# Encoder block on eight cores: later loading of constants and ssm weights, transposes in two steps, attention's tables prepared in the projection

**Profiler page.** The page is one execution under the profiler, slowest core; times in us unless marked ns, Lnnn a source line. Parts: engine busy times, 40 slices in busy tenths (PEclk is TensorE's granted clock), DMA queues, the critical chain, the costliest instruction groups (busy, mean ns, idle before and its releaser), DMA issues.

```text
span 1990.0 us, 30809 instructions; the slowest of 8 cores (1972.2 to 1990.0 us)
## 1 busy us (share of the span) xinstructions
PE 1840.0 (92%) x10280; PEld 920.2 (46%) x10280; DVE 927.7 (47%) x1548; ACT 681.7 (34%) x1178; POOL 379.3 (19%) x406
## 2 busy tenths in 40 slices
PE   5989887788999897999998799999999999999998
PEld 3656454444555553444443344444444444444443
DVE  4776488756788743565552123232322323232212
ACT  3644387756778761000101112121211212121111
POOL 1000233324455442242340000000000000000000
PEclk9988789999999998999999899999999999999999
DMA  8532522465444439677679920120202012020201
GB/s 205 153 118 93 101 89 92 149 123 174 143 143 131 162 123 244 183 210 236 208 169 197 142 95 33 43 85 29 89 11 96 32 43 85 32 85 12 85 1 53
DMA packets 99576, 223.77 MB, mean 112 GB/s; under 512 B 22944, under 2 KB 58272, under 8 KB 92704
## 3 DMA queue, kind: packets, MB, share of 16 engines
q1 hardware_dynamic: 66400, 169.88, 26.0%
q0 software_dynamic: 24480, 28.84, 10.1%
q10 hardware_dynamic: 8544, 23.07, 3.3%
HBM read 174.07 MB, written 76.01 MB: 126 GB/s over the span
## 4 chain that ended last, share of the span: by engine, by line
PE 77%; DVE 6%; DMA 6%; issue 6%; ACT 4%; another core or an unknown queue 1%; SPq 0%; DVEq 0%; POOL 0%; ACTq 0%; POOLq 0%
PE psum L726 15%; PE psum L707 15%; PE psum L712 15%; PE psum L584 9%; PE psum L662 5%; PE psum L648 5%; PE psum L398 3%; DVE arena L1123 3%; DMA arena<-w_fu 2%; PE psum L370 2%; DMA arena<-w_out 1%; PE psum L634 1%; PE psum L540 1%; PE psum L372 1%; DMA arena<-w_in 1%
## 5 line engine op out<-in xcount | busy, mean ns | idle before, releaser
L707 PE MATMUL psum<-arena 128*128 128x512 bf16 x1408 | 334.3, 380 | 8.3 <-DMA arena<-w_fu 5.5
L712 PE MATMUL psum<-arena 128*128 128x512 bf16 x1408 | 333.2, 379 | 0.0
L1328 DVE TENSOR_TENSOR arena<-psum,arena 128x512 bf16<-128x512 f32 x176 | 121.6, 691 | 434.9 <-PE psum L712 419.2
L726 PE MATMUL psum<-arena 128*128 128x512 bf16 x1408 | 309.0, 382 | 10.7 <-DMA arena<-w_fd 10.7
L933 ACT ACTIVATE arena<-psum 128x512 f32<-128x512 f32 x176 | 104.8, 596 | 458.0 <-PE psum L707 456.3
L584 PE MATMUL psum<-arena 128*128 128x512 bf16 x1024 | 237.7, 386 | 23.9 <-ACT arena L864 22.7
L726 PEld LDWEIGHTS psum<-arena 128*128 128x128 bf16 x1408 | 138.3, 98 | 180.1 <-issue 16.1
L712 PEld LDWEIGHTS psum<-arena 128*128 128x128 bf16 x1408 | 138.0, 98 | 166.9 <-issue 1.3
L707 PEld LDWEIGHTS psum<-arena 128*128 128x128 bf16 x1408 | 136.5, 98 | 169.9 <-issue 12.3
L1434 POOL TENSOR_SCALAR arena<-arena 128x1 f32<-128x1 f32 x64 | 12.2, 190 | 885.4 <-ACT arena L941 552.2
L584 PEld LDWEIGHTS psum<-arena 128*128 128x128 bf16 x1024 | 99.4, 99 | 141.0 <-issue 37.9
(11 more groups left out here) (137 smaller groups left out, 2260.2 us busy)
## 6 DMA issues: line engine op xcount, KB each, us to landing
arena<-x SPq DMA_DIRECT2D x64, 512.0 KB, 4.5
arena<-x2s SPq DMA_DIRECT2D x64, 512.0 KB, 4.4
tabs<-arena SPq DMA_DIRECT2D x16, 1024.0 KB, 4.1
arena<-tabs SPq DMA_DIRECT2D x32, 512.0 KB
sgs<-arena ACTq DMA_DIRECT2D x16, 1024.0 KB, 5.5
arena<-sgs SPq DMA_DIRECT2D x16, 1024.0 KB, 8.4
x2s<-arena SPq DMA_DIRECT2D x32, 512.0 KB, 5.3
y<-arena SPq DMA_DIRECT2D x32, 512.0 KB, 2.7
```

Of the source, the lines that this page charges most:

```text
L707: ins = PE.matmul(bank(mo % 2), lhsT=wfg[mo // 4][:, k, ms], rhs=hh[:, k, :], start=k == 0, stop=k == 7)
L712: ins = PE.matmul(bank(2 + mo % 2), lhsT=wfu[mo // 4][:, k, ms], rhs=hh[:, k, :], start=k == 0, stop=k == 7)
L726: ins = PE.matmul(bank(4 + half), lhsT=aT[:, mo, sub * 128:(sub + 1) * 128], rhs=wfd[:, mo, half * 512:(half + 1) * 512], start=mo == 0, s ...
L1328: DV.tensor_tensor(out=aT[:, mo, :], in0=bank(2 + mo % 2), in1=sgf[mo % 2], op=ALU.mult).then_inc(aT_done, 1)
```

**Old kernel.**

- time, median of 3: 1985.12 us (1983.51 to 1990.37)
- profiled execution: 1991.05 us, span 1990.0 us on its slowest core, core 6
- TensorE, VectorE, ScalarE, GpSimd busy over the span: 92%, 47%, 34%, 19%
- first 60 us, queue of SyncE (x, constants): 10.15 MB, 54.5% of 16 engines' time
- first 60 us, queue of GpSimd (weights): 2.62 MB, 30.9% of 16 engines' time
- TensorE busy, 0 to 10, 10 to 20, 20 to 30, 30 to 40 us: 0.96, 2.78, 5.36, 9.15 us
- TensorE busy, 60 to 100, 100 to 150, 150 to 200 us: 38.98, 44.50, 48.40 us
- granted TensorE clock, the same stretches: 1.00, 0.81, 0.81

**Reference program.**

```python
h = rmsnorm(x, norm1_g)
q, k, v, u, g_attn, g_ssm = split(h @ w_in)            # 512, 128, 128, 512, 1024, 1024 columns
attn = windowed_gqa(rope(q), rope(k), v, sink)         # |i-j| <= 128, 8 heads, 2 kv heads
ssm  = bidirectional_s5(u, lambda, dt, B, C, D, w_glu) # 32 groups x 16 channels, 64 complex states
x = x + (sigmoid(g_attn) * (attn @ w_attn_branch) + sigmoid(g_ssm) * (ssm @ w_ssm_branch)) @ w_out
x = x + (silu(h2 @ w_ffn_gate) * (h2 @ w_ffn_up)) @ w_ffn_down     # h2 = rmsnorm(x, norm2_g)
y = rmsnorm(x, norm_f_g)
```

**Modification.** The constants are stored in another order and loaded in two parts: gains, rope values of four tiles and the bf16 identity beside the first tile of x, and the rest behind the fourth. The ssm columns of the weights wait until the fourth tile of x is in. Tile 1's transposes move into the middle of tile 0's matmuls. A block's ssm matmul groups start a step later, with two groups in each of two steps, and its four groups of transposes go two to a step (the last two of a block one step on); in the last block the third and fourth use PSUM banks 5 and 3. PE's wait for X goes from the start of attention to its first output. The coefficients BB1, BB2, CA and CN are worked out in the projection, before the last block's ssm groups, with CT1 loaded at tile 28; BB1 and BB2 lie in the place of B1t and B2t. The exponential of the sink goes behind the last tile.

```diff
-for _n, _w in (("ident", 128), ("rope", 768), ("iota", 256),
-               ("kvals", 17), ("sgn1", 1), ("sgn2", 1), ("g1T", 8), ("g2T", 8), ("sink", 8), ("dcol", 32),
+for _n, _w in (("g1T", 8), ("rope", 768), ("ident", 128), ("iota", 256),
+               ("kvals", 17), ("sgn1", 1), ("sgn2", 1), ("g2T", 8), ("sink", 8), ("dcol", 32),
...
+NC0 = 8 + 4 * 24
...
-            return [(blk, j) for j in ((0, 1) if r == 0 else (8, 9, 10, 11) if r == 7 else (r + 1,))]
+            if r == 0:
+                return [(blk - 1, 10), (blk - 1, 11)] if blk >= 1 else []
+            return [(blk, j) for j in ((0, 1), (2, 3), (4,), (5,), (6,), (7,), (8, 9))[r - 1]]
+
+        def X_bank(blk, j):
+            return (6, 7, 5, 3)[j - 8] if blk == 3 else 6 + j % 2
...
-        BB1 = view(R2 + 49408, [64, 16], F32)
-        BB2 = view(R2 + 53504, [64, 16], F32)
+        BB1, BB2 = B1t, B2t
...
-        Cb = view(R4 + 35712, [32, 16])
+        Cb = view(R2 + 49408, [32, 16])
...
@@ PE, projection
                 for k in range(8):
+                    if i == 0 and k == 4:
+                        tr(1)
...
-                    if g4 >= 2:
+                    if g4 >= 2 and blk < 3:
                         PE.wait_ge(X_dve if j % 2 else X_act, 2 * blk + 1)
+                    if g4 == 2 and blk == 3:
+                        PE.wait_ge(QT_done, NT)
+                        PE.wait_ge(KT_done, NT)
...
-                if i + 1 < NT:
+                if 1 <= i < NT - 1:
                     tr(i + 1)
...
             qk_tr(NT - 1)
+            u_tile(2, 10)
+            u_tile(2, 11)
             for j in range(12):
                 u_tile(3, j)
@@ PE, attention
+                if it == 0:
+                    PE.wait_ge(X_dve, 8)
+                    PE.wait_ge(X_act, 8)
                 PE.wait_ge(P_done, scores_through(it))
...
-            PE.wait_ge(X_dve, 8)
-            PE.wait_ge(X_act, 8)
+            PE.wait_ge(cb2_in, 16)
@@ VectorE, projection
+            def pre8():
+                DV.wait_ge(pre_done, 1)
+                tt(BB1, B1t, tmp1, ALU.add)
+                tt(BB2, B2t, tmp2, ALU.add)
+
+            def coefs():
+                DV.wait_ge(ca_in, 16)
+                ts(CA, CA, C("sgn2"), ALU.mult)
+                ts(CN, CN, -1.0, ALU.mult).then_inc(tab_ready, 1)
...
+                if i == 24:
+                    pre8()
+                if i == 4:
+                    DV.wait_ge(c2_in, 16)
...
             qt(NT - 1)
+            u_tile(2, 11)
+            coefs()
             for j in range(1, 12, 2):
                 u_tile(3, j)
@@ VectorE, attention
-            DV.wait_ge(pre_done, 1)
-            DV.wait_ge(ca_in, 16)
-            tt(BB1, B1t, tmp1, ALU.add)
-            tt(BB2, B2t, tmp2, ALU.add)
-            DV.tensor_scalar(out=CA, in0=CA, scalar1=C("sgn2"), scalar2=None, op0=ALU.mult)
-            DV.tensor_scalar(out=CN, in0=CN, scalar1=-1.0, scalar2=None, op0=ALU.mult).then_inc(tab_ready, 1)
             DV.wait_ge(tab_ready, 1)
             DV.tensor_copy(out=Cb, in_=CA)
@@ GpSimd
             for c0, w in ((0, 768), (768, 512)):
+                if c0:
+                    PL.wait_ge(x_in[3], 16)
@@ SyncE
                 if t == 0:
-                    SP.dma_start(out=cstb, in_=cstb_d).then_inc(cb_in, 16)
-                    SP.dma_start(out=cst, in_=cst_d).then_inc(c_in, 16)
+                    SP.dma_start(out=cstb[:, 0:128], in_=cstb_d[:, 0:128]).then_inc(cb_in, 16)
+                    SP.dma_start(out=cst[:, 0:NC0], in_=cst_d[:, 0:NC0]).then_inc(c_in, 16)
+                if t == 3:
+                    SP.dma_start(out=cst[:, NC0:NCST], in_=cst_d[:, NC0:NCST]).then_inc(c2_in, 16)
+                    SP.dma_start(out=cstb[:, 128:NCSTB], in_=cstb_d[:, 128:NCSTB]).then_inc(cb2_in, 16)
+                if t == 28:
+                    SP.wait_ge(pre_done, 1)
+                    SP.dma_start(out=sgf1, in_=CT1_d).then_inc(ca_in, 16)
...
-            SP.wait_ge(pre_done, 1)
-            SP.dma_start(out=sgf1, in_=CT1_d).then_inc(ca_in, 16)
```

More of the change, by code:

```diff
@@ L233, in build @@
         xnb, junkb = [view(XS_OFF + 16384, [1024]), view(R4 + 45056, [1024])], sgf1.bitcast(BF16)
-        c_in, cb_in = sem("c_in"), sem("cb_in")
+        c_in, cb_in, c2_in, cb2_in = sem("c_in"), sem("cb_in"), sem("c2_in"), sem("cb2_in")
         wA_in, wu_in = [sem("wA_in%d" % k) for k in range(2)], sem("wu_in")
@@ L400, in u_tile @@
                 else:
-                    g4, pX = j - 8, bankb(6 + j % 2)
+                    g4, pX = j - 8, bankb(X_bank(blk, j))
                     PE.wait_ge(ucm_act, 4 * (blk + 1))
                     PE.wait_ge(ucm_dve, 4 * (blk + 1))
-                    if g4 >= 2:
+                    if g4 >= 2 and blk < 3:
                         PE.wait_ge(X_dve if j % 2 else X_act, 2 * blk + 1)
+                    if g4 == 2 and blk == 3:
+                        PE.wait_ge(QT_done, NT)
+                        PE.wait_ge(KT_done, NT)
                     for gi in range(8):
@@ L759, in u_tile @@
                     A.copy(out=X[:, :, g4 * 8:(g4 + 1) * 8, blk * 64:(blk + 1) * 64],
-                           in_=bankb(6).rearrange("p (g c k) -> p k g c", g=8, k=2)).then_inc(X_act, 1)
+                           in_=bankb(X_bank(blk, j)).rearrange("p (g c k) -> p k g c", g=8, k=2)).then_inc(X_act, 1)
             def pre_dt():
-                A.wait_ge(c_in, 16)
-                A.activation(out=esf, in_=C("sink"), func=AF.Exp).then_inc(es_exp, 1)
+                A.wait_ge(c2_in, 16)
                 A.activation(out=dtv, in_=C("ldt"), func=AF.Exp).then_inc(tab_act, 1)
@@ L796, in act_proj @@
             kt(NT - 1)
+            A.activation(out=esf, in_=C("sink"), func=AF.Exp).then_inc(es_exp, 1)
+            u_tile(2, 10)
             for j in range(0, 12, 2):
@@ L987, in u_tile @@
                     DV.tensor_copy(out=X[:, :, g4 * 8:(g4 + 1) * 8, blk * 64:(blk + 1) * 64],
-                                   in_=bankb(7).rearrange("p (g c k) -> p k g c", g=8, k=2)).then_inc(X_dve, 1)
+                                   in_=bankb(X_bank(blk, j)).rearrange("p (g c k) -> p k g c", g=8, k=2)).then_inc(X_dve, 1)
             lamr, lami = C("lamr"), C("lami")
```

**Estimate beforehand.** Transfers set the pace until about 28 us, a nearly full TensorE from 60 to 236 us, VectorE in attention; savings of 7, 6 and 5.5 us sum to 18.5 us, less 2 us for the clock: 1968.5 us (1960 to 1977).

**Outcome.** Change in run time: -0.66%.

The changed kernel takes 1972.33 us (median of 20), the one before 1990.49 us in the same series. Their ratio is 0.9934, with a 95% interval of 0.9908 to 0.9960: 0.66% faster, or 13.1 us of 1985.12 (7.9 to 18.3). A second series, run with the experiments, gave 0.9936 (0.9891 to 0.9982).

A forecast was written before the change was run, and what follows sets the result against it.

The forecast's parts named there:

- the 2 us that it held back for the clock: Projection, 100 to 200 us: 2 us set against the savings, as a denser TensorE may meet clock 0.81 earlier.
- The loads: Until about 28 us: 10.4 us of transfer taken out of the way of tiles 2 and 3; 7 us saved.
- The spread: 60 to 236 us: TensorE's transposes wait 8.9 us in four places for ScalarE; part comes back, 6 us saved.
- the shorter run of transposes at the end: End of the projection: some 1.5 us saved from the shorter run of transposes.
- The table setup: End of the projection: VectorE's table setup goes under the 17 us of the last ssm matmuls; 4.3 us saved.
- The strongest way to the other side: Constants and ssm weights collide with tiles 4 to 7, lower clock begins 40 us earlier; all given back, about 1990 us.

**Why the prediction was right in its direction and wrong in its sum.**

The main cause of the outcome is the schedule of the projection. Three savings reach the end of attention, and two pieces of work that the change itself puts ahead of what TensorE waits for take a part of them back. The mark is the start of attention's last score matmul, as the mean over the cores of one profile of each kernel. With the spread of the transposes alone it comes 8.9 us earlier than before; with the later loading alone 5.3 us; the table setup in the projection adds 4.2 us to the loading. Those are 18.4 us. The whole change brings 13.1 us at that mark and 12.7 us at the end of the program (mean spans 1976.7 and 1964.0 us). With the two pieces moved, and no work taken away, it brings 18.7 us at that mark and 19.6 us of time.

- Direction and time: forecast 1968.5 us (1960 to 1977), 16.6 us faster; measured 1972.33 us, and by the ratio 13.1 us faster (7.9 to 18.3). Faster was right, though by 0.66% alone, and the gain was overstated. That the forecast came as near as it did is in part luck: the 2 us that it held back for the clock stand for something that did not happen, and cover a part of what the two pieces cost.
- The loads were put at 7 us, from 10.4 us of transfers taken from ahead of tiles 2 and 3, less what comes back beside tiles 4 to 7. They gave 4.9 us at the start of attention's first score matmul (the first score, below). The term was too large: the weights' part of the chain only fell from 13.12 to 10.44 us and the x tile's from 8.13 to 6.26 us, 4.6 us in all. Why 10.4 us of transfers are worth no more was not tried.
- The spread was put at 6 us, from 8.9 us of waits, and the shorter run of transposes at the end at 1.5 us more: 7.5 us, measured 8.9 us at the last score and 10.8 us at the first. The reading was right. What was missed is that a wait here costs more than its length: with only ScalarE's sines moved from tile 14 to 16 the transposes' waits fell by 3.1 us (9.8 to 6.7 us), tile 18 came 5.3 us earlier and the first score 6.2 us. Behind the wait of 4.9 us at tile 15 the clock stood at 0.68 between 104 and 108 us on a core that had 1.00 from 100 to 104 and from 112 to 116 us, and at 0.50, the lower of the two levels (1.2 GHz), on another. The Trainium skill, in "TensorE: Matmul & The Clock Gate", Part 1, says that an idle TensorE goes to 1.2 GHz; the trace agrees, with 0.56 and 0.50 at 104 to 108 us on core 6 of the first profile.
- The table setup was put at 4.3 us and measured 4.2 us: attention is held by VectorE, so the 2.35 + 0.40 + 0.35 us and their gaps that left its front came off its end. (With the 1.5 us for the shorter run this is 5.8 us; the forecast's sum took 5.5.)
- The step that failed is the one from parts to the sum: the prediction put what the change moves into the projection at nothing. It had the table setup go under the last ssm matmuls, where the change puts two of its sums at tile 24, and it had no term for the sink's exponential. The sums for BB1 and BB2 (1.82 us in the chain, two of 1.21 us) stand ahead of the evacuation of the next tile, right behind a copy of X; TensorE then waits 2.3 us for that tile. The exponential stands ahead of the copy that frees the bank of the last block's first matmuls, and it brings a table load of 1.28 us with it, which otherwise stands at attention's first exponential; the wait there is 1.9 us. The Trainium skill, in "ScalarE: Activation LUTs", What ACT_TABLE_LOAD costs, gives about 1283 ns for a table load; the trace agrees, with 1.28 us, and of the drain of about 1380 ns that the page adds this place shows nothing. Behind both waits TensorE's clock falls (0.59 and 0.63 over the next 4 us): eight transposes take 1.01 us and not 0.61, eight ssm matmuls 3.48 us and not 1.73. Moving these two pieces, with no work taken away, brought the first score from 214.5 to 209.0 us and the time down by another 6.6 us. Of these 5.5 us, 2.7 are there at the last tile's transposes (182.3 against 179.6 us) and belong to the sums; the other 2.8 come behind them, where the exponential stood.
- The parts could not show this. In the change without the spread the sums stand at tile 24 too and cost nothing (its last tile is transposed at 187.2 us, with the loading alone at 187.5), so their price comes with the spread; and no part had the exponential in its new place.
- The prediction took 2 us off for a denser TensorE meeting the clock of 0.81 earlier, since the profile before had it from 100 to 200 us. That is a property of an execution and not of the program: profiled a second time, the kernel before had 0.81 on two cores and 0.98 on the other six, with the same wait of 4.9 us on all. A core with 0.81 started its scores at 237 us and not at 225 us. In the profiles of the whole change and of its parts no core had it in the projection, but two of these (the loading alone, and the change without the spread) kept the wait of 4.9 us, so that wait alone does not bring it. What does is open.
- The strongest way to the other side, the constants and ssm weights colliding with tiles 4 to 7 and an earlier low clock, did not come: with the loads alone tile 3 is transposed 5.3 us earlier than before (27.6 against 32.9 us, means of the cores), and the last tile still 5.0 us earlier (187.5 against 192.5 us).

The sums and the exponential were not moved one at a time; the split above is read from the starts of the tiles. Nor was it tried why the two moved pieces gain 5.6 us at the last score and 6.6 us of time.

**What to carry to other kernels.**

When work is moved from a stage's front into a denser stage, look for the engine instruction it lands in front of: here a 2.4 us pair of sums and a 1.5 us exponential with its table load cost 2.7 and 2.8 us ahead of an evacuation and a copy that the busy engine waits for. With the sums behind the last tile, the exponential at tile 9 and the table load in attention's front, which VectorE holds, no cost of them shows at attention's end. Price a wait of TensorE of some microseconds with the slower matmuls behind it: here 3.1 us less of waiting brought 5.3 us. And time the parts of a composite change at one stage boundary: where they add up to more than the whole, look for a wait that two parts make together (here the sums with the spread) or that stands in no part (here the exponential).

**What the runs showed of the hardware.**

- A clock of 0.81, between the two levels, was held by some cores of a die through most of 118 to 270 us while others of the same die, with the same program, had 1.00 in most of that time (second profile of the kernel before, 120 to 220 us: 0.81 on core 6, 0.98 on core 4). In the feed-forward stage of the first profile, 1200 to 1400 us, all eight cores have TensorE busy 199 to 200 us of 200 at a clock of 1.00. The Trainium skill, in "TensorE: Matmul & The Clock Gate", Seeing it yourself, tells of a limiter that takes a whole die to 13/16 of the clock while three or more of its cores run dense matmuls; the level agrees (0.81), but that it takes the whole die and holds with the load does not agree with these two rows, and the measurement decides.
- A clock of 0.81 cost a core some 12 us of the 225 us up to its first score (237.6 against 225.3 us).
